# A decoder layer with product-key experts: one decoding of expert numbers, two turned tiles, a residual and two attention steps change places

## The chip, the cores and the metric

The kernel runs on all 8 cores of one Trainium2 chip (trn2), one program for all, each core with its own 64 of the 512 tokens. The time is the device time of the slowest core in microseconds; the lower the better.

## What is computed

One decoder layer with float32 inputs. The tokens are normalised and projected; one half of the heads does sparse attention (a compressed, a selected and a window part), the other half sliding-window attention with sinks; their output, projected by `w_out`, is added to the residual. Behind that stands the part where most of the time goes:

```
def peer_ffn(h, wq, keys, u, v):
    q = (h @ wq).reshape(B, T, PEER_HEADS, 2, PEER_DKEY // 2)
    s = jnp.einsum('bthcd,hcnd->bthcn', q, keys)
    s1, i1 = lax.top_k(s[..., 0, :], PEER_TOPK)
    s2, i2 = lax.top_k(s[..., 1, :], PEER_TOPK)
    cand = s1[..., :, None] + s2[..., None, :]
    cidx = i1[..., :, None] * PEER_NKEYS + i2[..., None, :]
    cs, ci = lax.top_k(cand, PEER_TOPK)
    eidx = take_along_axis(cidx, ci); gate = softmax(cs)
    act = gelu(einsum('cd,ced->ce', h, u[eidx]))
    return einsum('ce,ced->cd', gate * act, v[eidx])
```

Each token has 8 heads with 16 experts each out of 16384, and an expert is a row of `u` and a row of `v` with 1024 floats each. The output is normalised once more.

## The kernel before, in words

The 64 own tokens of a core are worked on in two waves of 32. With 4 heads side by side, 32 tokens fill the 128 partitions, so that a wave has 2 head groups and the core 4; a group has 16 experts for each partition, which makes 64 steps (`TILES`), called n below. For each step POOL issues one indirect DMA (L960), a gather of 128 rows of 8 KB, one row `u` and one row `v` side by side, which is 1.05 MB. It lands in one of nine slots: slots 4 to 8 lie in the tile `v_rows`, slots 0 to 3 in the tile `wo`, which holds the output projection's weights until both waves are projected. The first eight gathers use slots 4 to 7 alone, twice over: gathers 0 to 3 start as soon as their expert numbers are there, gather n of 4 to 7 waits until step n - 4 is mixed, gathers 8 to 11 wait until `out_made` tells that the second wave's output projection is done. The last four steps gather `u` and `v` apart.

A step is a chain over three engines: DVE multiplies the landed `u` rows with the normalised tokens and sums (`dot`, L1190, one instruction of 128x1024); ACT takes gelu (L840); DVE multiplies with the gate (`weights`, L1202); ACT spreads the weights on a diagonal (L845); PE adds weight times `v` rows into a PSUM bank (`mix`, L640, four matmuls, shown as eight records). The first mix of a wave is preceded by `start_mix` (L633), which puts the residual into that bank.

The expert numbers come from DVE. `route_first(i)` finds the best eight of each half and of their sums and decodes them (`decode(i, 0, 8)`, L1097 to L1119), `route_second(i)` does the same with the second eight (`decode(i, 8, TOPK)`, 9 instructions); gathers 1 to 7 need the first decoding, gathers 8 to 15 the second (semaphore `routed`). For head group 0 both stand ahead of step 0.

While this starts, the second wave's attention is not done yet. PE turns probabilities (`turn(n)`, L410) which DVE has scaled (`scale(n)`, L1062), ACT copies them out of PSUM (`keep_turned`, L740), PE weighs the values (`weigh(s)`, L429, `weigh_compressed`, L437), ACT copies the result (`keep_out`, L296), and PE projects it (`project_out`, L448). Also, PE makes the queries of the second head group (`peer_queries(0, 1)`, L594), ACT copies them (L814), PE turns them (L603), ACT copies again (L820), PE makes the scores (L611).

Every engine works strictly in the order in which the code issues; the places between the steps are written by hand with `if n == ...`. ACT's order around step 0 is: the copies of the turned tiles, the exponentials, `keep_queries`, `gate_exponentials`, an automatic load of the gelu table, then gelu of step 0. Behind the spread of step 1 come two `keep_out` of the second wave, which wait for `weigh_compressed(1)`, and only then the gelu of step 2.

Of the kernel before, what the change touches and what calls it, by code (L numbers as in the profile page):

```python
# [123 lines left out]
def program(nc, w, out):  # L124
# [174 lines left out]
    with ctx, nc.Block() as block:  # L299
# [54 lines left out]
        def _(pe):  # L354
# [49 lines left out]
            def turn(n):  # L404
                wave, kind, g, width = step_of(n)
                pe.wait_ge(S["scaled"], n + 1)
                if n >= 2:
                    pe.wait_ge(S["pT_kept"], n - 1)
                for c in range(width // P):
                    mm = pe.transpose(turned_ps(n)[:, c, :], probs[:, n % P_RING, c * P:(c + 1) * P], ident)  # L410
                mm.then_inc(S["p_turned"], 1)
# [187 lines left out]
            def turn_queries(wave, i):  # L599
                at = 2 * wave + i  # L600
                pe.wait_ge(S["pq_kept"], at + 1)
                for c in range(2):
                    mm = pe.transpose(ps[:, PQT_BANK[wave], c * P:(c + 1) * P], q_rows[:, c * P:(c + 1) * P], ident)  # L603
                mm.then_inc(S["pq_turned"], 1)
# [54 lines left out]
            turn(6)  # L659
            turn(7)  # L660
            weigh(3)
            peer_queries(0, 1)
            turn(8)
            turn(9)
            turn_queries(0, 1)
            peer_scores(0, 1)
            weigh(4)
            start_mix(0)
            turn(10)
            for n in range(TILES):  # L670
                mix(n)
                if n == 0:
                    turn(11)
                    weigh(5)
                    weigh_compressed(1)
                if n == 1:
                    pe.wait_ge(S["gated"], 1)
                    project_out(1, PAIRS)
                    project_out(1, PAIRS + 1)
                    project_out(1, PAIRS + 2)  # L680
                if n == 2:
                    project_out(1, PAIRS + 3)
                    project_out(1, 0)
                    project_out(1, 1)
                if n == 3:
                    project_out(1, 2)
                    project_out(1, 3)
                if n == 5:
                    turn_h(1)
                if n == 6:  # L690
                    peer_queries(1, 0)
                if n == 7:
                    sum_h(1)
                    turn_queries(1, 0)
                    peer_scores(1, 0)
                if n == 9:
                    send_h(1)
                if n == 11:
                    peer_queries(1, 1)
                if n == 12:  # L700
                    turn_queries(1, 1)
                    peer_scores(1, 1)
                if n == 15:
                    start_mix(1)
                if n == TILES // 2 + 3:
                    sum_f(0)
# [3 lines left out]
        def _(act):  # L710
# [148 lines left out]
            spread_h(0)  # L859
            keep_turned(6)  # L860
            keep_turned(7)
            exponentials(10)
            exponentials(11)
            keep_queries(1)
            keep_turned(8)
            keep_turned(9)
            keep_queries_turned(1)
            for n in range(TILES):
                tile(n)
# [126 lines left out]
        def _(dve):  # L996
# [163 lines left out]
            def route_second(i):  # L1160

                sc = ps[:, PS_BANK[i], 0:2 * NK].rearrange("p (c n) -> p c n", c=2)
                own_step.wait()
                for c in range(2):
                    own_step.add(dve.match_replace(rest[:, c, :], top[:, c, 0:8], sc[:, c, :], -3.0e38))
                own_step.wait()
                for c in range(2):
                    own_step.add(dve.max(top[:, c, 8:16], rest[:, c, :]))
                own_step.wait()
                for a3, b3 in ((0, 1), (1, 0), (1, 1)):  # L1170
                    candidates(a3, b3)
                for c in range(2):
                    own_step.add(dve.max_index(topi[:, c, 8:16], top[:, c, 8:16], rest[:, c, :]))
                own_step.wait()
                own_step.add(dve.match_replace(crest, best[:, 0:8], cand, -3.0e38))
                own_step.add(dve.tensor_copy(topf[:, :, 8:16], topi[:, :, 8:16]))
                own_step.wait()
                own_step.add(dve.max(best[:, 8:16], crest))
                own_step.wait()
                own_step.add(dve.max_index(besti[:, 8:16], best[:, 8:16], crest))  # L1180
                dve.tensor_scalar(gate[:, i, :], best[:, :], best[:, 0:1], None, ALU.subtract).then_inc(S["gated"], 1)
                own_step.wait()
                decode(i, 8, TOPK)

            def dot(n):

# [132 lines left out]
            for n in range(TILES):  # L1319
                if n == TILES // 2:  # L1320
                    dve.wait_ge(S["h_spread"], 4)
                dot(n)
                if n == 0:
                    scale(10)
                if n == 5:
                    add_residual(1)
                    square_h(1)
# [5 lines left out]
                    finish_h(1)  # L1333
                weights(n)
                if n == 0:
                    scale(11)
                if n == 8:
                    route_first(1)
                    route_second(1)
# [98 lines left out]
```

## Time and profile before

| | us |
|---|---|
| median of 3 runs | 314.99 (313.64 to 315.77) |
| the profiled execution | 315.25 |
| its span, slowest core (0) | 313.5 |
| spans of the 8 cores | 308.4 to 313.5 |
| bytes moved by DMA | 97.53 MB, mean 311 GB/s over the span |

The span is from a core's first to its last instruction; 1.75 us lie around it. Times below are microseconds from the span's start. An idle time in square brackets is that of the engine ahead of a row, with what ended it.

### The profile page before, as it was taken

Reading aid. Unit: us, or ns where it says so; the run is one execution under the profiler, and the core shown is the slowest. Engines: PE = TensorE matmul, PEld = TensorE weight load, DVE = VectorE, ACT = ScalarE, POOL = GpSimd, SP = SyncE. Lnnn points to the kernel's source line nnn. Section 1 sums busy time; section 2 is a strip of 40 time slices with the busy share of each in tenths; the row PEclk is TensorE's granted clock in tenths of the full one; section 3 lists DMA queues with packets and bytes.
Section 4 is the critical chain, followed back from the end, with each engine's and each line's share of the span. In section 5 each row is a group of like instructions: output and inputs, shape, how many; then the busy total and the mean of one; then the engine's idle time right before and its main releaser. Section 6 shows DMA issues by size and latency. Waiting matters only on the chain.

```text
span 313.5 us, 4301 instructions; the slowest of 8 cores (308.4 to 313.5 us)
## 1 busy us (share of the span) xinstructions
PE 185.0 (59%) x1524; PEld 95.8 (31%) x1524; DVE 178.2 (57%) x520; ACT 104.6 (33%) x259; POOL 112.4 (36%) x99
## 2 busy tenths in 40 slices
PE   7799999999997883814840654046332424233250
PEld 6578898455544550401310110001000000000010
DVE  1775570057379845687389878957435454535620
ACT  2767063249324531211360331063212142211210
POOL 0100404415045047422250686076545453355000
PEclk9798899999997996765995555555555555555555
DMA  6999999989997989999999999999999999999950
GB/s 176 290 321 330 341 334 312 336 289 347 326 349 231 291 281 312 331 348 340 337 338 337 344 326 330 344 327 321 343 331 344 332 344 335 338 328 335 315 195 17
DMA packets 15317, 97.53 MB, mean 311 GB/s; under 512 B 1712, under 2 KB 2240, under 8 KB 6464
## 3 DMA queue, kind: packets, MB, share of 16 engines
q0 software_dynamic: 9824, 67.12, 64.3%
q1 hardware_dynamic: 5472, 30.14, 29.7%
q8 instruction: 12, 0.20, 0.2%
q14 instruction: 9, 0.07, 0.1%
HBM read 96.99 MB, written 0.26 MB: 310 GB/s over the span
## 4 chain that ended last, share of the span: by engine, by line
DMA 39%; PE 37%; DVE 10%; ACT 4%; issue 4%; POOL 3%; SPq 1%; POOLq 0%; ACTq 0%; DVEq 0%
DMA wo<-in_uv,expert 28%; DMA wo<-in_uv,tail 6%; PE ps L594 5%; PE ps L640 4%; DMA v_rows<-in_uv,expert 3%; PE ps L376 3%; PE ps L368 3%; PE ps L377 3%; PE ps L484 2%; DMA r<-in_xT 2%; DVE wo L1190 2%; PE ps L491 2%; PE ps L401 2%; PE ps L627 2%; PE ps L448 2%
## 5 line engine op out<-in xcount | busy, mean ns | idle before, releaser
L640 PE MATMUL ps<-v_rows,rstd_b 128*32 128x256 f32 x304 | 37.0, 575 | 60.1 <-ACT rstd_b L845 59.5
L960 POOL DMA_INDIRECT v_rows<-in_uv,expert x36 | 44.2, 1229 | 58.9 <-PE ps L640 44.8
L1190 DVE CUSTOM_DVE_ANT_0 v_rows<-v_rows,r 128x1024 f32<-128x1024 f32 x38 | 46.5, 1222 | 24.3 <-DMA v_rows<-in_uv,expert 24.3
L640 PE MATMUL ps<-wo,rstd_b 128*32 128x256 f32 x208 | 26.8, 606 | 51.3 <-ACT rstd_b L845 50.2
L840 ACT ACTIVATE act_out<-act_in,stat 128x1 f32<-128x1 f32 x64 | 18.9, 295 | 112.5 <-DVE act_in L1190 112.5
L960 POOL DMA_INDIRECT wo<-in_uv,expert x24 | 32.6, 1358 | 35.7 <-PE ps L640 32.2
L1190 DVE CUSTOM_DVE_ANT_0 wo<-wo,r 128x1024 f32<-128x1024 f32 x26 | 31.8, 1222 | 15.1 <-DMA wo<-in_uv,expert 15.1
L640 PEld LDWEIGHTS ps<-v_rows,rstd_b 128*32 128x32 f32 x304 | 7.6, 132 | 86.7 <-ACT rstd_b L845 84.7
L1202 DVE SCALAR_TENSOR_TENSOR wgt<-act_out,rgsum,gate 128x1 f32<-128x1 f32 x64 | 14.0, 219 | 31.4 <-ACT act_out L840 31.3
L845 ACT ACTIVATE rstd_b<-own,wgt 128x32 f32<-128x32 f32 x64 | 20.6, 321 | 20.4 <-DVE wgt L1202 20.4
L640 PEld LDWEIGHTS ps<-wo,rstd_b 128*32 128x32 f32 x208 | 5.2, 136 | 72.4 <-ACT rstd_b L845 68.2
L594 PE MATMUL ps<-r 128*32 128x256 f32 x256 | 17.2, 429 | 1.3 <-issue 1.3
L376 PE MATMUL ps<-x_lo,k_hi 128*128 128x512 f32 (+1 forms) x40 | 15.9, 405 | 0.0
L377 PE MATMUL ps<-x_hi,k_lo 128*128 128x512 f32 (+1 forms) x40 | 15.7, 401 | 0.0
L368 PE MATMUL ps<-x_hi,k_hi 128*128 128x512 f32 (+1 forms) x40 | 11.8, 412 | 3.1 <-ACT x_hi L750 3.1
L594 PEld LDWEIGHTS ps<-r 128*32 128x32 f32 x256 | 9.7, 125 | 8.8 <-issue 4.9
L727 ACT ACTIVATE r<-r,nmin 128x512 f32<-128x512 f32 (+1 forms) x12 | 7.7, 643 | 9.1 <-DVE nmin L1040 9.1
L898 POOL TENSOR_TENSOR stat<-stat,half 128x1 f32<-128x1 f32 x4 | 2.3, 567 | 22.8 <-DVE stat L1026 22.7
L386 PE MATMUL ps<-v_hi,x_hi 128*128 128x256 f32 (+2 forms) x32 | 9.9, 310 | 0.0
L387 PE MATMUL ps<-v_lo,x_hi 128*128 128x256 f32 (+2 forms) x32 | 9.5, 298 | 0.0
L368 PEld LDWEIGHTS ps<-x_hi,k_hi 128*128 128x128 f32 x40 | 7.9, 212 | 5.2 <-ACT x_hi L750 3.8
L388 PE MATMUL ps<-v_hi,x_lo 128*128 128x256 f32 (+2 forms) x32 | 9.5, 297 | 0.0
(183 smaller groups left out, 338.2 us busy)
## 6 DMA issues: line engine op xcount, KB each, us to landing
r<-in_wq SPq DMA_DIRECT2D x4, 2048.0 KB, 21.1
r<-in_w_q SPq DMA_DIRECT2D x8, 512.0 KB, 13.1
r<-in_w SPq DMA_DIRECT2D x2, 2048.0 KB, 16.7
wo<-in_w_out SPq DMA_DIRECT2D x1, 4096.0 KB, 18.3
r<-in_xT SPq DMA_DIRECT2D x8, 256.0 KB, 7.3
k_raw<-in_w_k SPq DMA_DIRECT2D x3, 512.0 KB, 8.9
r<-in_w_v SPq DMA_DIRECT2D x1, 1376.0 KB, 15.1
keys<-in_keys SPq DMA_DIRECT2D x1, 1024.0 KB, 17.1
```

What stands on the lines that cost most here:

```text
L368: pe.matmul(dst, k_hi[:, n % 2, k, :], x_hi[:, k, cols], start=(k == 0), stop=False)
L376: pe.matmul(dst, k_hi[:, n % 2, b, :], x_lo[:, b, cols], start=False, stop=False)
L377: mm = pe.matmul(dst, k_lo[:, n % 2, b, :], x_hi[:, b, cols], start=False, stop=(b == KD - 1))
L386: pe.matmul(dst, x_hi[:, k, ts], v_hi[:, k, 0:width], start=(k == 0), stop=False)
L387: pe.matmul(dst, x_hi[:, k, ts], v_lo[:, k, 0:width], start=False, stop=False)
L594: mm = pe.matmul(ps[hh * WT:(hh + 1) * WT, PQ_BANK[wave], 0:256], hT[:, b, c * WT:(c + 1) * WT], wq[2 * i + hh // 2][:, 2 * c + b, hh % 2 ...
L640: mm = pe.matmul(ps[c * WT:(c + 1) * WT, MIX_BANK[wave], 0:QUARTER], spread[:, n % 4, :], v_part(n)[:, c * QUARTER:(c + 1) * QUARTER], sta ...
L840: act.activation(act_out[:, n:n + 1], act_in[:, n:n + 1], ACT.Gelu_apprx_tanh, scale=stat[:, col:col + 1]).then_inc(S["geluded"], 1)
L845: act.activation(spread[:, n % 4, :], diag, ACT.Copy, scale=wgt[:, n:n + 1]).then_inc(S["spread_set"], 1)
L960: pool.indirect_dma_start(rows, None, table, bass.IndirectOffsetOnAxis(ap=at, axis=0)).then_inc(got, 16)
L1190: dve.tensor_tensor_reduce(u_part(n), u_part(n), h_reps[n // (TILES // 2)], 1.0, 0.0, ALU.mult, ALU.add, act_in[:, n:n + 1]).then_inc(S["d ...
L1202: dve.scalar_tensor_tensor(out=wgt[:, cols], in0=act_out[:, cols], scalar=rgsum[:, i:i + 1], in1=gate[:, i, s:s + BATCH], op0=ALU.mult, op ...
```

## The change

No instruction is added or taken away. On DVE, `decode(0, 8, TOPK)` leaves its place ahead of the first dot and goes behind the first weights, and the two scalings 10 and 11 stand together ahead of it. On PE, `turn(8)` and `turn(9)` go ahead of `peer_queries(0, 1)`; `start_mix(0)` goes ahead of the scores; `turn(10)` goes behind the first mix; `weigh(5)` and `weigh_compressed(1)` go behind the second mix. On ACT, the copies of turned tiles 8 and 9 go ahead of exponentials 10 and 11.

```diff
@@ PE
             weigh(3)
-            peer_queries(0, 1)
             turn(8)
             turn(9)
+            peer_queries(0, 1)
             turn_queries(0, 1)
+            start_mix(0)
             peer_scores(0, 1)
             weigh(4)
-            start_mix(0)
-            turn(10)
             for n in range(TILES):
                 mix(n)
                 if n == 0:
+                    turn(10)
                     turn(11)
+                if n == 1:
                     weigh(5)
                     weigh_compressed(1)
-                if n == 1:
                     pe.wait_ge(S["gated"], 1)
@@ ACT
             keep_turned(7)
+            keep_turned(8)
+            keep_turned(9)
             exponentials(10)
             exponentials(11)
             keep_queries(1)
-            keep_turned(8)
-            keep_turned(9)
             keep_queries_turned(1)
@@ DVE, route_second
                 own_step.wait()
-                decode(i, 8, TOPK)
+                if i:
+                    decode(i, 8, TOPK)
@@ DVE, the steps
                 dot(n)
-                if n == 0:
-                    scale(10)
@@
                 weights(n)
                 if n == 0:
+                    scale(10)
                     scale(11)
+                    decode(0, 8, TOPK)
```

What this does to the orders is shown at three places. In the changed kernel all lines of DVE's steps have a number higher by one (L1191 for L1190, L1203 for L1202). First DVE, around the dot of step 0 (`v_rows,act_in`). Before, from the last instructions of the decoding (`hot`, `picked`, `expert`):

```order
L1114 TENSOR_TENSOR hot<-hot,topf 128x256
L1116 TENSOR_REDUCE picked<-hot 128x16
L1119 SCALAR_TENSOR_TENSOR expert<-picked 128x8
L1190 ISA v_rows,act_in<-v_rows,r 128x1024
L1190 ISA act_in 128x1
L1054 TENSOR_SCALAR rsum<-sums 128x1
L1056 RECIPROCAL rsum<-rsum 128x1
L1062 TENSOR_SCALAR r<-r,rsum,gsig 128x512
L1198 RECIPROCAL rgsum<-gsum 128x1
L1202 SCALAR_TENSOR_TENSOR wgt<-act_out,rgsum,gate 128x1
```

and now, from the gate's subtraction (L1181) on:

```order
L1181 TENSOR_SCALAR gate<-best 128x16
L1191 ISA v_rows,act_in<-v_rows,r 128x1024
L1191 ISA act_in 128x1
L1199 RECIPROCAL rgsum<-gsum 128x1
L1203 SCALAR_TENSOR_TENSOR wgt<-act_out,rgsum,gate 128x1
L1054 TENSOR_SCALAR rsum<-sums 128x1
L1056 RECIPROCAL rsum<-rsum 128x1
L1062 TENSOR_SCALAR r<-r,rsum,gsig 128x512
L1054 TENSOR_SCALAR rsum<-sums 128x1
L1056 RECIPROCAL rsum<-rsum 128x1
L1062 TENSOR_SCALAR r<-r,rsum,gsig 128x512
```

The dot has nothing of the decoding ahead of it, the weights (`wgt`) have no scaling ahead of them, and the decoding (from L1097) stands behind both scalings. Second, DVE ahead of the dot of step 1. Before:

```order
L1198 RECIPROCAL rgsum<-gsum 128x1
L1202 SCALAR_TENSOR_TENSOR wgt<-act_out,rgsum,gate 128x1
L1054 TENSOR_SCALAR rsum<-sums 128x1
L1056 RECIPROCAL rsum<-rsum 128x1
L1062 TENSOR_SCALAR r<-r,rsum,gsig 128x512
L1190 ISA v_rows,act_in<-v_rows,r 128x1024
```

and now:

```order
L1103 TENSOR_TENSOR abf<-ab 128x16
L1110 TENSOR_TENSOR hot<-abf,own 128x256
L1114 TENSOR_TENSOR hot<-hot,topf 128x256
L1116 TENSOR_REDUCE picked<-hot 128x16
L1119 SCALAR_TENSOR_TENSOR expert<-picked 128x8
L1191 ISA v_rows,act_in<-v_rows,r 128x1024
L1191 ISA act_in 128x1
```

Before, one scaling stands between the weights of step 0 and the dot of step 1; now the end of the decoding stands directly ahead of that dot. Third, PE from `peer_queries(0, 1)` (L594) to the mixes (L640). Before, from row `ps<-r` on:

```order
L594 MATMUL ps<-r 32x256 x32
L410 MATMUL ps<-small,r 128x128 x8
L603 MATMUL ps<-small,q_rows 128x128 x2
L611 MATMUL ps<-keys,q_peer 32x128 x8
L429 MATMUL ps<-v_rows,vals 64x128 x8
L633 MATMUL ps<-own,small 128x256
L410 MATMUL ps<-small,r 128x128 x4
L640 MATMUL ps<-v_rows,rstd_b 32x256 x4
L410 MATMUL ps<-small,r 128x128 x4
L429 MATMUL ps<-v_rows,vals 64x128 x8
L437 MATMUL ps<-r,vc 64x128 x2
L640 MATMUL ps<-v_rows,rstd_b 32x256 x4
```

and now, the same stretch:

```order
L410 MATMUL ps<-small,r 128x128 x8
L594 MATMUL ps<-r 32x256 x32
L603 MATMUL ps<-small,q_rows 128x128 x2
L633 MATMUL ps<-own,small 128x256
L611 MATMUL ps<-keys,q_peer 32x128 x8
L429 MATMUL ps<-v_rows,vals 64x128 x8
L640 MATMUL ps<-v_rows,rstd_b 32x256 x4
L410 MATMUL ps<-small,r 128x128 x8
L640 MATMUL ps<-v_rows,rstd_b 32x256 x4
L429 MATMUL ps<-v_rows,vals 64x128 x8
L437 MATMUL ps<-r,vc 64x128 x2
L448 MATMUL ps<-wo,x_own 32x256 x12
```

Two turned tiles (eight transposes, L410) moved ahead of the queries, the residual (L633) ahead of the scores (L611), the turn of tile 10 behind the first mix, and the weighing (L429, L437) behind the second mix.

## Rows read from the trace of the kernel before

**Rows 1.** the page, 40 slices of 7.84 us: busy tenths of the DMA engines

```profile
DMA  6999999989997989999999999999999999999950
```

**Rows 2.** the page, chain that ended last, by line

```profile
DMA wo<-in_uv,expert 28%; DMA wo<-in_uv,tail 6%; PE ps L594 5%; PE ps L640 4%; DMA v_rows<-in_uv,expert 3%; PE ps L376 3%; PE ps L368 3%; PE ps L377 3%; PE ps L484 2%; DMA r<-in_xT 2%; DVE wo L1190 2%; PE ps L491 2%; PE ps L401 2%; PE ps L627 2%; PE ps L448 2%
```

**Rows 3.** windows, core 0: length, busy by engine, PEclk, DMA share, GB/s

```profile
96.00:98.00 2.00, 0.66 (x8) 0.42 (x8) 1.90 (x7) 0.47 (x2) 1.02 (x2) 1.00 0.58 81
100.00:102.00 2.00, 2.00 (x24) 1.28 (x20) 1.90 (x10) 0.00 (x0) 0.79 (x1) 0.50 1.04 324
110.00:112.00 2.00, 1.84 (x28) 1.20 (x28) 1.23 (x2) 0.96 (x5) 0.57 (x1) 1.00 0.79 283
112.00:114.00 2.00, 2.00 (x40) 1.41 (x40) 1.16 (x4) 0.72 (x3) 0.94 (x1) 1.00 0.77 131
150.00:300.00 150.00, 57.43 (x495) 13.59 (x494) 91.61 (x256) 42.41 (x121) 67.64 (x51) 0.55 0.99 334
```

**Rows 4.** timeline, POOL, core 0, gathers 4 to 8 (start, length)

```profile
109.20 1.37 POOL L960 DMA_INDIRECT v_rows<-in_uv,expert  x1 [8.42 <-PE ps L640]
112.49 0.94 POOL L960 DMA_INDIRECT v_rows<-in_uv,expert  x1 [1.92 <-PE ps L640]
114.31 1.02 POOL L960 DMA_INDIRECT v_rows<-in_uv,expert  x1 [0.87 <-PE ps L640]
116.44 0.95 POOL L960 DMA_INDIRECT v_rows<-in_uv,expert  x1 [1.12 <-PE ps L640]
117.81 1.57 POOL L960 DMA_INDIRECT wo<-in_uv,expert  x1 [0.42 <-issue]
```

**Rows 5.** timeline of DVE on core 0, decoding, dots and first weights

```profile
102.12 0.17 DVE L1097 TENSOR_SCALAR ab<-besti 128x8 uint32<-128x8 uint32 x1
...
104.23 1.23 DVE L1190 CUSTOM_DVE_ANT_0 v_rows<-v_rows,r 128x1024 f32<-128x1024 f32 x1
...
107.56 0.22 DVE L1202 SCALAR_TENSOR_TENSOR wgt<-act_out,rgsum,gate 128x1 f32<-128x1 f32 x1 [1.17 <-ACT act_out L840]
...
108.53 1.22 DVE L1190 CUSTOM_DVE_ANT_0 v_rows<-v_rows,r 128x1024 f32<-128x1024 f32 x1
...
110.99 1.22 DVE L1190 CUSTOM_DVE_ANT_0 v_rows<-v_rows,r 128x1024 f32<-128x1024 f32 x1 [0.43 <-DMA v_rows<-in_uv,expert]
...
117.33 1.23 DVE L1190 CUSTOM_DVE_ANT_0 v_rows<-v_rows,r 128x1024 f32<-128x1024 f32 x1 [2.24 <-DMA v_rows<-in_uv,expert]
...
120.97 1.22 DVE L1190 CUSTOM_DVE_ANT_0 v_rows<-v_rows,r 128x1024 f32<-128x1024 f32 x1 [1.82 <-DMA v_rows<-in_uv,expert]
...
130.88 1.22 DVE L1190 CUSTOM_DVE_ANT_0 wo<-wo,r 128x1024 f32<-128x1024 f32 x1
```

**Rows 6.** timeline of ACT on core 0

```profile
105.15 0.39 ACT L820 COPY q_peer<-ps 128x256 f32<-128x256 f32 x1
...
105.85 1.28 ACT L840 ACT_TABLE_LOAD   x1
...
111.67 0.43 ACT L296 COPY x_own<-ps 128x128 f32<-128x128 f32 x2 [0.75 <-PE ps L437]
112.25 0.29 ACT L840 ACTIVATE act_out<-act_in,stat 128x1 f32<-128x1 f32 x1 [0.15 <-DVE act_in L1190]
```

**Rows 7.** timeline of PE on core 0

```profile
86.94 3.66 PE L594 MATMUL ps<-r 128*32 128x256 f32 x64
...
98.22 5.35 PE L594 MATMUL ps<-r 128*32 128x256 f32 x64 [1.26 <-issue]
...
110.16 1.09 PE L429 MATMUL ps<-v_rows,vals 128*64 128x128 f32 x16 [0.68 <-ACT v_rows L740]
...
112.08 1.50 PE L448 MATMUL ps<-wo,x_own 128*32 128x256 f32 x24
```

**Rows 8.** timeline of core 6: turn ahead of mix 0, gather 4

```profile
104.47 0.66 PE L410 MATMUL ps<-small,r 128*128 128x128 f32 x4 [1.48 <-DVE r L1062]
...
106.09 1.45 POOL L960 DMA_INDIRECT v_rows<-in_uv,expert  x1 [7.19 <-PE ps L640]
```

## The prediction

> **What bounds the kernel now.** I read the page's slices first, then the windows, then the timelines of POOL, DVE, ACT and PE around the change. The DMA engines are busy nine tenths or more in nearly every slice from the second on, and the two weakest slices that matter, the 13th (94 to 102 us) and the 15th (110 to 118 us), are those around the change [rows 1]. Behind them nothing is free: from 150 to 300 us the DMA share is 0.99 at 334 GB/s [rows 3], so that a gather of 1.05 MB takes 1.05 / 0.334 = 3.1 us of the queue. The chain that ended last is mostly gathers, with 28, 6 and 3% on their rows [rows 2]. So a microsecond that DVE or PE saves is worth nothing by itself; what counts is whether the gathers' queue runs dry while it fills, which is decided before about 125 us. Time lost there is not made up later, and time won there reaches the end in full.
>
> Where does it run dry? Between 96 and 98 us the share is 0.58, as the weights have landed and the first gathers start; the change moves nothing ahead of them, since their expert numbers come from the first decoding. From 110 to 112 it is 0.79 and from 112 to 114 it is 0.77 [rows 3]: 0.42 + 0.46 = 0.88 us idle. POOL had waited 8.42 us for mix 0 before it issued gather 4 at 109.20 [rows 4]. Its data was awaited by the dot at 117.33 [rows 5]. That idle time, 0.9 us, is all that an earlier mix 0 can win on core 0.
>
> **The change part by part. Mix 0 comes earlier.** On core 0 the dot of step 0 at 104.23 is not what is late: decoding starts at 102.12 [rows 5], so it takes 104.23 - 102.12 = 2.11 us, but ACT copies the turned queries at 105.15 and the gelu table loads from 105.85 for 1.28 us [rows 6], to 107.13, when that dot is long over. What delays that copy are tiles 8 and 9, turned by PE and copied by ACT just ahead of it; in the new order they are done before the queries. The turn of the queries then follows their first copy directly, which I put at 0.7 us earlier (bounds: 0 if the queries' matmuls start later by what the turns take, 1.1 if both turns go out of the way whole; the 8.42 us wait is far above either). Gelu, weights, spread and mix follow as now, so gather 4 is issued at about 108.5 instead of 109.20. On core 6 the picture differs: the first mix stands behind the turn of tile 10, which waited 1.48 us for DVE's scaling [rows 8], and the scaling stands behind the dot behind the decoding. There both go, and gather 4, now at 106.09, comes about 2 us earlier (2.11 for the decoding at most, as the table is loaded by then).
>
> **The second dot comes later.** Behind the weights of step 0 stand two scalings and the decoding. The weights start at 107.56 and the next dot at 108.53 [rows 5], with one scaling between; less 0.13 for the weights a scaling is 0.84 us. With weights 0 at 106.9: 106.9 + 0.1 + 2 x 0.84 + 2.11 = 110.8 for dot 1, against 108.53. A dot reaches the issue of its gather in 114.31 - 110.99 = 3.3 us [rows 4, 5]. So gather 5 goes at 114.1 against 112.49 [rows 4], 1.6 us later.
>
> **The third gelu comes later still.** The wait is new: gelu of step 2 stands on ACT behind the two `keep_out`, these wait for `weigh_compressed(1)`, and PE now does that behind mix 1. From the start of weigh(5) at 110.16 [rows 7] to the `keep_out` at 111.67 [rows 6] it is 1.5 us, and gelu of step 2 starts at 112.25. Behind that waiting gelu stand all later spreads, and behind these the mixes and POOL's gathers. Mix 1 would end at 113.8; then 1.5 to the `keep_out`, 0.6 to gelu 2, which gives 115.9. From gelu 2 at 112.25 to gather 6 at 114.31 it is 2.1 us, and mix 2 must now also let 1.50 us of projection [rows 7] pass, of which most lies beside gelu, weights and spread: 115.9 + 2.1 = 118.0, 3.7 later than now. Gather 7 follows with the next projection at about 120.1 (116.44 now), and gather 8, which waits for the whole projection, at 121.5 (117.81 now) [rows 4]. The decoding's later end (110.8) delays nothing, as gather 8 needs it only at 121.
>
> **What of it reaches the queue.** A late issue costs nothing while earlier gathers still move. The slack now, from issue to dot: gather 4 117.33 - 109.20 = 8.1 us (that queue ran dry), gather 5 120.97 - 112.49 = 8.5, gather 8 130.88 - 117.81 = 13.1 [rows 4, 5]. What a gather takes alone no row shows. From below it is 3.1, its data alone; from above 8.1. From the 8.1 I take off 0.4, since this issue took 1.37 and the others about 0.95 [rows 4], and 0.7, since at a share of 0.78 the tail of gather 3 was still moving: 7.0. Then gather 5 lands at 114.1 + 7.0 = 121.1, where it now is awaited to 120.97, a loss of 0.1. With (120.97 - 117.33) = 3.6 us for each next one at this stage, gather 6 lands now at 124.6, and then at 118.0 + 7.0 = 125.0, or behind gather 5 at 124.7: 0.4 late, to which the unevenness of 16 queues, of which some end early, adds what I put at 0.2. Gather 7, at 120.1 + 7.0 = 127.1, is behind gather 6 anyway, and gather 8 (121.5 + 7.0 = 128.5) has over 2 us to spare. Sum on core 0: 0.6 us slower, as the 0.9 that gather 4 could win is taken again by gathers 5 and 6. At 3.1 us each all is hidden and 0.9 is won; at 8.1, gather 5 lands at 122.2, gather 6 at 126.1 against 124.6, which costs 1.5 us. On core 6, and cores of its kind, gather 5 starts from 2 us earlier and loses nothing; but the time is that of the slowest core, now core 0.
>
> The profiled execution took 315.25 us, 0.3 above the median of 314.99, so the sum gives 315.9 for it and 315.6 against the median. By the Trainium skill (DMA: Bandwidth & Descriptors, section Anatomy of one DMA — SWDGE (gpsimd) path) a transfer issued from GpSimd costs about 2 us and its bytes at 436 GB/s, an estimate of 4.4 us for such a gather. By that rule no gather would be late and the sum would be 315.0 - 0.9 = 314.1; the trace's 8.1 us of a gather whose queue had idle time speaks against it.
>
> **Rivals.** First, slower: the queue runs dry once more, at gather 6. The mechanism is the order of `weigh(5)` behind mix 1 with the `keep_out` ahead of gelu 2 on ACT; it decides once a gather alone needs more than about 6.6 us (124.6 - 118.0). For it speaks that all eight gathers use four slots, so that at most four are under way; against it, that even in the weakest window with the first gathers moving the share is still 0.77 [rows 3]. It costs 1.5 us at 8.1, and if the whole lateness of 3.7 us came through it would be 318.7. I put this case at 316.5 to 318.7.
>
> Second, faster: PE's clock stays up. `peer_queries` takes 5.35 us from 98.22 after 1.26 us of idleness, where its twin for the first head group took 3.66 [rows 7], and the granted clock was 0.50 from 100 to 102 [rows 3], the lower level of 1.2 GHz, after a window with PE busy for 0.66 of 2 us. The turns of tiles 8 and 9 now fill that idleness. If the clock stays at 2.4 GHz, the queries end 1.7 us earlier and gather 4 goes at 106.8, gather 5 at 112.4 as now, gather 6 at 116.3, to land by 123.3 at 7.0 us, before it is due. The gain is the 0.9 us: 314.1. Against it: part of that idleness is no wait that a row shows, and more than 0.9 can't be won. By the Trainium skill (TensorE: Matmul & The Clock Gate, section HAM oscillation — how this bites in real kernels) waits between bursts of matmuls throttle PE again and joining the bursts avoids it, which would give this same 314.1; the fall of the clock behind the idle stretch agrees.
>
> Third, the change does not do what it says where it matters: core 0's table load, and not the dot, sets mix 0, and gathers 5 and later are covered. Then nothing moves beyond 0.3 us: 315.0.
>
> **How the numbers follow.** Chances: the forecast of 315.6 0.4, slower 0.2, faster 0.2, no effect 0.15, something else 0.05. The range takes in the bounds and the spread of the runs: 314.99 - 0.9 and 0.7 below it for 313.4, and 314.99 + 1.5 with 1.2 for part of the 3.7 above it for 317.7. About 1%, 3.1 us, is what a measurement here can tell from no change. Faster by more would need three times the idle time there is: 0.03. Slower by more needs nearly all of the 3.7 us: 0.07. The rest is 0.9.
>
> **What would show it.** In the profile after, dot 0 of core 0 comes right behind the gate's subtraction or the landing, gather 4 at 107 to 108.7, dot 1 at about 110.8, gelu 2 directly behind the `keep_out`, gathers 6 to 8 later by 2 to 4 us, and a DMA share below 1 somewhere from 113 to 121 us instead of from 110 to 114. From 150 us on the share stays 0.99. I am wrong if gather 6 is not later, or if its lateness costs nothing though it is, or if the time moves by more than 2 us.

## The result, and the profile after

| kernel | median us | ratio to before, 95% interval |
|---|---|---|
| before, beside it | 315.77 | |
| changed | 318.22 (317.97 to 321.64) | 1.011 [1.0072, 1.0147] |

The changed kernel is slower, by a little over 1%. One of the five executions of the kernel before, at 326.12 us, was in a slower state, and since all ratios here are taken from fast executions alone, 1.011 is not the quotient of the two medians. Two more comparisons of the same code, in other jobs, gave 1.0203 [1.0165, 1.0241] and 1.0139 [1.0113, 1.0165], so the loss is 1.1 to 2.0%. Its profiled execution took 318.77 us with a span of 316.9 on core 0, against 315.25 and 313.5.

The page's slices of DMA busy time first, each 7.92 us long:

```profile
DMA  6999999999989967999999989999999999999960
```

The 12th slice (87 to 95 us) holds the weakness at the start of the gathers that stood in the 13th before. The 15th and 16th (111 to 127 us) read 6 and 7; before, they read 8 and 9 [rows 1]. The windows on core 0 (length, busy time by engine with PE first, granted clock, DMA share, GB/s) place it:

```profile
96.00:98.00 2.00, 2.00 (x41) 1.23 (x43) 1.93 (x12) 2.00 (x6) 1.39 (x3) 1.00 0.79 201
...
108.00:112.00 4.00, 1.53 (x14) 0.72 (x16) 2.81 (x7) 0.62 (x2) 0.14 (x1) 0.60 0.98 340
112.00:116.00 4.00, 3.54 (x34) 2.24 (x34) 1.22 (x2) 0.95 (x4) 0.81 (x1) 0.50 0.56 201
116.00:120.00 4.00, 4.00 (x47) 2.13 (x43) 2.67 (x7) 1.24 (x4) 0.95 (x1) 0.54 0.45 178
120.00:124.00 4.00, 3.03 (x48) 1.26 (x37) 1.31 (x7) 0.62 (x2) 1.95 (x3) 0.81 0.81 268
150.00:300.00 150.00, 63.24 (x494) 15.19 (x490) 90.57 (x254) 42.33 (x121) 63.81 (x52) 0.52 0.99 332
```

Idle time of the queue is (1 - 0.56) x 4 = 1.8 us from 112 to 116, (1 - 0.45) x 4 = 2.2 from 116 to 120, and 0.8 from 120 to 124, in sum 4.7 us. Before it was 0.9 from 110 to 114 [rows 3], which is 3.8 less. From 150 us on the share is 0.99 as before: nothing is given back. The granted clock is the second thing to see: 0.60, 0.50, 0.54, where it was 1.00 from 110 to 114 [rows 3]. The gathers on POOL, among them gather 0 at 93.49 and 4 to 8:

```profile
93.49 0.95 POOL L960 DMA_INDIRECT v_rows<-in_uv,expert  x1 [1.10 <-DVE expert L1149]
...
105.97 1.07 POOL L960 DMA_INDIRECT v_rows<-in_uv,expert  x1 [7.10 <-PE ps L640]
111.86 0.95 POOL L960 DMA_INDIRECT v_rows<-in_uv,expert  x1 [4.82 <-PE ps L640]
118.47 0.95 POOL L960 DMA_INDIRECT v_rows<-in_uv,expert  x1 [5.67 <-PE ps L640]
121.14 0.95 POOL L960 DMA_INDIRECT v_rows<-in_uv,expert  x1 [1.72 <-PE ps L640]
122.69 0.97 POOL L960 DMA_INDIRECT wo<-in_uv,expert  x1 [0.60 <-issue]
```

This execution issued gather 0 1.9 us earlier than that of before did (93.49 against 95.41 in the profile of before), ahead of all that the change moves, so times are compared from gather 0 on. Counted so, the span grew from 313.5 - 95.4 = 218.1 us to 316.9 - 93.5 = 223.4, by 5.3 and not by 3.4: the early start hid 1.9 us. Of the 5.3, 3.8 are the idle time above. Gather 4 came after 12.5 us (13.8 before), gather 5 after 18.4 (17.1), gather 6 after 25.0 (18.9), gather 7 after 27.7 (21.0), gather 8 after 29.2 (22.4) [rows 4]. DVE has the landings, where a dot waited for one, and the dots of steps 0 to 2:

```profile
101.00 1.22 DVE L1191 CUSTOM_DVE_ANT_0 v_rows<-v_rows,r 128x1024 f32<-128x1024 f32 x1 [0.72 <-DMA v_rows<-in_uv,expert]
...
104.30 0.22 DVE L1203 SCALAR_TENSOR_TENSOR wgt<-act_out,rgsum,gate 128x1 f32<-128x1 f32 x1 [1.52 <-ACT act_out L840]
...
108.25 1.23 DVE L1191 CUSTOM_DVE_ANT_0 v_rows<-v_rows,r 128x1024 f32<-128x1024 f32 x1
...
109.98 1.22 DVE L1191 CUSTOM_DVE_ANT_0 v_rows<-v_rows,r 128x1024 f32<-128x1024 f32 x1
...
119.07 1.23 DVE L1191 CUSTOM_DVE_ANT_0 v_rows<-v_rows,r 128x1024 f32<-128x1024 f32 x1 [0.60 <-DMA v_rows<-in_uv,expert]
...
121.95 0.42 DVE L1268 TENSOR_TENSOR own<-own,ps 128x256 f32<-128x256 f32 x1 [1.65 <-PE ps L448]
...
123.98 1.24 DVE L1191 CUSTOM_DVE_ANT_0 v_rows<-v_rows,r 128x1024 f32<-128x1024 f32 x1 [1.01 <-DMA v_rows<-in_uv,expert]
...
129.31 1.22 DVE L1191 CUSTOM_DVE_ANT_0 v_rows<-v_rows,r 128x1024 f32<-128x1024 f32 x1 [3.50 <-DMA v_rows<-in_uv,expert]
```

Dot 0 (101.00) waits for its landing, dot 1 (108.25) directly follows the decoding, and dot 5 waits 0.60 us at 119.07; then comes gather 6, awaited until 123.98, and gather 7, awaited for 3.50 us until 129.31. The same dots 6 and 7 before:

```profile
124.43 1.23 DVE L1190 CUSTOM_DVE_ANT_0 v_rows<-v_rows,r 128x1024 f32<-128x1024 f32 x1 [1.30 <-DMA v_rows<-in_uv,expert]
...
127.80 1.23 DVE L1190 CUSTOM_DVE_ANT_0 v_rows<-v_rows,r 128x1024 f32<-128x1024 f32 x1 [1.55 <-DMA v_rows<-in_uv,expert]
```

From gather 0 on, the landing of gather 5 is awaited until 25.6 us in both kernels (120.97 before [rows 5], 119.07 now). Gather 6 is awaited until 30.5 instead of 29.0, and gather 7 until 35.8 instead of 32.4. So the loss enters with gather 6 and mostly with gather 7.

The 128x256 row at 121.95 is a wait that I had not named: the residual of the second wave, on DVE between dot 5 and weights 5, now stands 1.65 us for PE's projection. ACT and PE show why gathers 6 and 7 left late:

```profile
102.60 1.28 ACT L840 ACT_TABLE_LOAD   x1
...
109.51 0.30 ACT L840 ACTIVATE act_out<-act_in,stat 128x1 f32<-128x1 f32 x1 [1.87 <-DVE act_in L1191]
...
114.12 0.43 ACT L296 COPY x_own<-ps 128x128 f32<-128x128 f32 x2 [3.71 <-PE ps L437]
114.44 0.31 ACT L840 ACTIVATE act_out<-act_in,stat 128x1 f32<-128x1 f32 x1
115.04 0.32 ACT L845 ACTIVATE rstd_b<-own,wgt 128x32 f32<-128x32 f32 x1 [0.29 <-DVE wgt L1203]
```

```profile
95.99 2.84 PE L594 MATMUL ps<-r 128*32 128x256 f32 x48
...
105.60 1.42 PE L410 MATMUL ps<-small,r 128*128 128x128 f32 x8
110.47 1.08 PE L640 MATMUL ps<-v_rows,rstd_b 128*32 128x256 f32 x8 [3.46 <-ACT rstd_b L845]
111.48 1.98 PE L429 MATMUL ps<-v_rows,vals 128*64 128x128 f32 x16
113.39 0.69 PE L437 MATMUL ps<-r,vc 32*64 32x128 f32 x4
114.54 2.79 PE L448 MATMUL ps<-wo,x_own 128*32 128x256 f32 x24 [0.46 <-ACT x_own L296]
117.07 1.11 PE L640 MATMUL ps<-v_rows,rstd_b 128*32 128x256 f32 x8
117.92 2.39 PE L448 MATMUL ps<-wo,x_own 128*32 128x256 f32 x24
```

Gelu of step 1 runs at 109.51, the `keep_out` only at 114.12 after 3.71 us of waiting, gelu of step 2 right behind it at 114.44 (112.25 before [rows 6]), though its dot had run at 109.98. On PE, mix 1 at 110.47 follows 3.46 us of idleness, and from there the same work takes longer: the weighing 1.98 (1.09 before), three blocks of the projection 2.79 and then 2.39 (1.50 before) [rows 7].

What mix 2 waits for last is on PE itself. Its spread on ACT is done at 115.04 + 0.32 = 115.4, but mix 2 starts at 117.07, without idle time ahead of it, directly behind the three blocks of the projection that started at 114.54. The `keep_out` thus hands the lateness on twice: to gelu 2 on ACT, and to the projection on PE, which is the later of the two by 1.7 us.

### The profile page after: what moved, and what is told of

It reads as the page before. It is cut to its first block, busy times and chain, and to the rows that moved or that the text cites. A ratio compares the mean times of both kernels' runs of the same rounds, so it can differ in the third digit from the quotient of the medians.

```text
span 316.9 us, 4301 instructions; the slowest of 8 cores (312.4 to 316.9 us)
## 1 busy us (share of the span) xinstructions
PE 190.6 (60%) x1524; PEld 97.5 (31%) x1524; DVE 178.1 (56%) x520; ACT 104.6 (33%) x259; POOL 107.1 (34%) x99
## 4 chain that ended last, share of the span: by engine, by line
DMA 41%; PE 31%; DVE 15%; ACT 5%; issue 4%; POOL 2%; SPq 1%; POOLq 0%; ACTq 0%; DVEq 0%
DMA wo<-in_uv,expert 23%; DMA r<-in_wq 8%; PE ps L594 6%; DMA wo<-in_uv,tail 6%; PE ps L640 4%; DVE v_rows L1191 4%; DVE wo L1191 3%; PE ps L368 3%; PE ps L376 3%; PE ps L377 3%; PE ps L484 2%; ACT act_out L840 2%; DMA v_rows<-in_uv,expert 2%; DMA r<-in_xT 2%; PE ps L627 2%
## 5 line engine op out<-in xcount | busy, mean ns | idle before, releaser
L640 PE MATMUL ps<-v_rows,rstd_b 128*32 128x256 f32 x304 | 38.1, 586 | 59.4 <-ACT rstd_b L845 53.8
L1191 DVE CUSTOM_DVE_ANT_0 v_rows<-v_rows,r 128x1024 f32<-128x1024 f32 x38 | 46.5, 1223 | 20.5 <-DMA v_rows<-in_uv,expert 20.5
L640 PE MATMUL ps<-wo,rstd_b 128*32 128x256 f32 x208 | 27.1, 612 | 48.9 <-ACT rstd_b L845 48.4
L840 ACT ACTIVATE act_out<-act_in,stat 128x1 f32<-128x1 f32 x64 | 18.9, 295 | 109.4 <-DVE act_in L1191 109.4
L960 POOL DMA_INDIRECT wo<-in_uv,expert x24 | 30.0, 1248 | 35.7 <-PE ps L640 32.2
L1191 DVE CUSTOM_DVE_ANT_0 wo<-wo,r 128x1024 f32<-128x1024 f32 x26 | 31.8, 1223 | 14.2 <-DMA wo<-in_uv,expert 14.1
L640 PEld LDWEIGHTS ps<-v_rows,rstd_b 128*32 128x32 f32 x304 | 8.3, 135 | 86.0 <-ACT rstd_b L845 78.5
L1203 DVE SCALAR_TENSOR_TENSOR wgt<-act_out,rgsum,gate 128x1 f32<-128x1 f32 x64 | 14.1, 220 | 35.7 <-ACT act_out L840 35.6
L640 PEld LDWEIGHTS ps<-wo,rstd_b 128*32 128x32 f32 x208 | 5.2, 137 | 70.2 <-ACT rstd_b L845 66.8
L594 PE MATMUL ps<-r 128*32 128x256 f32 x256 | 19.6, 432 | 3.1 <-issue 2.8
L594 PEld LDWEIGHTS ps<-r 128*32 128x32 f32 x256 | 10.6, 123 | 11.9 <-issue 7.8
L448 PE MATMUL ps<-wo,x_own 128*32 128x256 f32 x128 | 10.9, 476 | 0.5 <-ACT x_own L296 0.5
## 6 DMA issues: line engine op xcount, KB each, us to landing
r<-in_w SPq DMA_DIRECT2D x2, 2048.0 KB, 17.1
wo<-in_w_out SPq DMA_DIRECT2D x1, 4096.0 KB, 19.6
keys<-in_keys SPq DMA_DIRECT2D x1, 1024.0 KB, 18.7
```

Source lines behind the costliest of these rows:

```text
L448: mm = pe.matmul(ps[c * WT:(c + 1) * WT, OUT_BANK, 0:QUARTER], oT[:, b, wave_tokens(wave)], wo[:, b, c * QUARTER:(c + 1) * QUARTER], start ...
L594: mm = pe.matmul(ps[hh * WT:(hh + 1) * WT, PQ_BANK[wave], 0:256], hT[:, b, c * WT:(c + 1) * WT], wq[2 * i + hh // 2][:, 2 * c + b, hh % 2 ...
L640: mm = pe.matmul(ps[c * WT:(c + 1) * WT, MIX_BANK[wave], 0:QUARTER], spread[:, n % 4, :], v_part(n)[:, c * QUARTER:(c + 1) * QUARTER], sta ...
L840: act.activation(act_out[:, n:n + 1], act_in[:, n:n + 1], ACT.Gelu_apprx_tanh, scale=stat[:, col:col + 1]).then_inc(S["geluded"], 1)
L960: pool.indirect_dma_start(rows, None, table, bass.IndirectOffsetOnAxis(ap=at, axis=0)).then_inc(got, 16)
L1191: dve.tensor_tensor_reduce(u_part(n), u_part(n), h_reps[n // (TILES // 2)], 1.0, 0.0, ALU.mult, ALU.add, act_in[:, n:n + 1]).then_inc(S["d ...
```

## The experiments

Three explanations stood at the start. **Order**: gelu 2 waits for the `keep_out`, and that for the weighing behind mix 1. **Decoding**: dot 1 stands behind the decoding. **Clock**: PE, idle for 3.46 us ahead of mix 1, runs what follows at a granted clock of about 0.5. A fourth, **joint**, was formed after the first four runs: the decoding makes mix 1 late, and only what hangs on mix 1 hands this on. All ratios are to the kernel before on the same chip and come with their 95% interval; gather times are counted from gather 0, on core 0 of the profiled execution. The queue's share is the DMA share from 104 to 128 us on core 0, where before has 0.96 and the changed kernel 0.78. Core 0 is one core and not always the slowest, so the two last columns tell of the mechanism and the ratio of the time; gather 0 itself left between 93 and 98 us on this core, from run to run.

| run | edit | ratio | gathers 4, 5, 6 | share |
|---|---|---|---|---|
| (before) | | 1 | 13.8, 17.1, 18.9 | 0.96 |
| (changed) | | 1.011 [1.0072, 1.0147] | 12.5, 18.4, 25.0 | 0.78 |
| e1 | weighing back | 1.004 [1.0009, 1.0071] | 11.1, 16.6, 18.4 | 0.99 |
| e2 | decoding back | 1.0021 [1.0002, 1.004] | 12.1, 15.5, 19.3 | 1.00 |
| e3 | 12 matmuls ahead of mix 1 | 1.0077 [1.0049, 1.0105] | see e10 | see e10 |
| e4 | both back | 0.9997 [0.9975, 1.0019] | 12.1, 17.9, 20.7 | 0.94 |
| e5 | changed, again | 1.0203 [1.0165, 1.0241] | 12.3, 18.3, 24.9 | 0.79 |
| e6 | decoding alone | 1.0038 [1.0023, 1.0053] | 12.5, 17.6, 20.5 | 0.97 |
| e7 | weighing alone | 1.0008 [0.9991, 1.0025] | 12.6, 15.3, 19.1 | 0.98 |
| e8 | weighing back, decoding later | 0.9999 [0.9985, 1.0013] | 12.3, 16.4, 19.6 | 0.99 |
| e9 | changed, third time | 1.0139 [1.0113, 1.0165] | 12.1, 18.1, 24.7 | 0.80 |
| e10 | as e3, beside e9 | 1.0074 [1.0049, 1.01] | 12.2, 17.7, 21.5 | 0.92 |
| e11 | keep_out one step later | 1.0059 [1.0035, 1.0083] | 12.1, 18.1, 21.1 | 0.92 |
| e12 | decoding and weighing alone | 1.0111 [1.0084, 1.0137] | 12.4, 17.5, 24.2 | 0.87 |

e1 to e4 shared one job and chip, e5 to e8 another, e9 to e12 a third. e10 is the kernel of e3, and its profile is the one read.

**e1, the weighing back ahead of mix 1.**

```diff
                 if n == 0:
                     turn(10)
                     turn(11)
+                    weigh(5)
+                    weigh_compressed(1)
                 if n == 1:
-                    weigh(5)
-                    weigh_compressed(1)
```

> The changed kernel with weigh(5) and weigh_compressed(1) back ahead of mix 1; the decoding stays ahead of dot 1. Order theory (what hurts is that gelu of step 2 waits on ACT for the keep_out, which wait for the weighing behind mix 1): PE does the weighing while it waits for mix 1, gelu 2 no longer waits, gather 6 goes within 5.5 us of dot 1 (it took 10.2 in the changed kernel), and the ratio to before falls from 1.011 to 1.000 to 1.004. Decoding theory (what hurts is dot 1 behind the decoding): gathers 5 to 8 stay late and the ratio stays at 1.008 or more.

Gather 6 left 18.4 us after gather 0 and not 25.0, and the ratio is 1.004. That is what the order theory wanted, at the upper end of what it allowed. The decoding theory by itself is not dead (gather 5 still left 16.6 to 18.2 us after gather 0, by core), but it does not carry the whole. In the same job the kernel with both edits back (e4) had 0.9997, so the decoding's place is a candidate for the 0.4% that is left here.

**e2, the decoding back ahead of dot 0.**

```diff
-                if i:
-                    decode(i, 8, TOPK)
+                decode(i, 8, TOPK)
...
                     scale(11)
-                    decode(0, 8, TOPK)
```

> The changed kernel with the decoding back ahead of dot 0; the weighing stays behind mix 1. Decoding theory: ratio 0.998 to 1.002. Order theory: mix 1 is about 2 us earlier, but gelu 2 still waits for keep_out behind it; about half of the loss stays, ratio 1.003 to 1.007. Clock theory (the 3.5 us of idle PE ahead of mix 1 halve its clock, and the halved clock makes the late part twice as long): without the idle time the clock stays at 1.00 to 116 us, and the ratio is 1.003 or less.

1.0021: just outside what the decoding theory allowed at its top, less than the order theory wanted, and within the clock theory. Undoing either edit takes most of the loss away. So the two are not costs that add up. The clock theory's other half failed: on core 4, the slowest of this run, PE still stood idle 1.48 us ahead of mix 1, and from 112 to 120 us the clock was at 0.58 and 0.56. Gather 6 left 22.2 us after gather 0 there, later than the 19.3 of core 0.

```profile
111.82 0.64 PE L640 MATMUL ps<-v_rows,rstd_b 128*32 128x256 f32 x8 [1.48 <-ACT rstd_b L845]
```

```profile
112.00:116.00 4.00, 3.54 (x36) 2.10 (x32) 1.77 (x4) 0.91 (x4) 1.78 (x1) 0.58 0.98 334
116.00:120.00 4.00, 4.00 (x48) 2.24 (x44) 2.27 (x5) 0.65 (x3) 0.85 (x1) 0.56 0.92 303
```

**e3, work for the idle PE.**

```diff
                     turn(10)
                     turn(11)
+                    for _ in range(12):
+                        pe.matmul(ps[:, 7, 0:P], ident, ident, start=True, stop=True)
```

> The changed kernel with 12 extra matmuls of 128x128 (identity by identity into bank 7, which nothing reads then) between the turn of tile 11 and mix 1. Clock theory: the granted clock stays at 1.00 until about 118 us, weigh(5) takes 1.1 us and not 1.98, three blocks of the projection 1.5 and not 2.8, gather 6 goes 2 us earlier, and the ratio falls to 1.003 to 1.007. Order and decoding theories: 1.009 to 1.013, as only order counts.

1.0077 is below 1.011, but the intervals overlap, and the changed kernel was not in the same job. It decides nothing by itself; e10 repeats it.

**e4, both back.** The edits of e1 and e2 together.

> The changed kernel with both back: decoding ahead of dot 0, weighing ahead of mix 1. What stays are the two turned tiles ahead of the second queries, the residual ahead of the scores, the turn of tile 10 behind mix 0. All theories: gather 4 0.7 to 2 us earlier than before, gathers 5 and 6 no later, the idle time of the queue from 100 to 125 us not above that of before, ratio 0.996 to 1.000. If it is above 1.004, the part that hurts is one of those three.

0.9997: the two turned tiles, the residual and the turn of tile 10 behind mix 0 neither win nor lose anything that can be measured. Gather 4 was earlier, as forecast, and it was worth nothing. On core 0 gathers 5 and 6 went later than before (17.9 and 20.7 against 17.1 and 18.9), which I had not expected and which stays unexplained.

**e5, the changed kernel again.**

> The changed kernel once more, beside the parts alone on one chip. All theories: ratio 1.007 to 1.015, gathers 6 to 8 from 25 us after gather 0 on, the queue idle for 4 us or more from 100 to 130 us.

The gathers came as expected, the ratio was larger than expected, 1.0203. The same code loses 1.1% beside one set of runs and 2.0% beside another; what makes the difference was not settled. Comparisons below are within one job.

**e6, the decoding alone,** on the kernel before: behind weights and scalings of step 0, all else in place.

```diff
-                decode(i, 8, TOPK)
+                if i:
+                    decode(i, 8, TOPK)
...
                 if n == 0:
                     scale(11)
+                    decode(0, 8, TOPK)
```

> The kernel before, with the decoding of the second eight moved behind the weights and both scalings of step 0, and nothing else. Joint theory (formed from the first four runs: the decoding makes mix 1 late, and only because the weighing and the keep_out stand behind mix 1 is that lateness handed on to gathers 6 to 8): gather 5 is 1.5 to 2 us late, gathers 6 to 8 at most 1 us, ratio 1.000 to 1.004. Decoding theory: 1.008 or more.

**e7, the weighing alone,** on the kernel before.

```diff
                 if n == 0:
                     turn(11)
-                    weigh(5)
-                    weigh_compressed(1)
                 if n == 1:
+                    weigh(5)
+                    weigh_compressed(1)
```

> The kernel before, with weigh(5) and weigh_compressed(1) moved behind mix 1, and nothing else. Joint theory: mix 1 is about 0.6 us earlier, as it waits no longer for the weighing, gelu 2 waits for the keep_out until about 1.5 us behind mix 1, gather 6 is 1 to 2 us late, ratio 1.000 to 1.004, and the sum of this and the decoding alone stays under the 1.011 of both. Order theory by itself: 1.006 or more.

1.0038 and 1.0008. Added they make 1.0046; the changed kernel beside them had 1.0203. Each alone leaves gather 6 at 20.5 and 19.1 us, both together at 24.9. By the ratios the joint theory holds and the two single ones fall: a late mix 1 costs 0.4% while nothing hangs on it, something hanging on mix 1 costs nothing measurable while mix 1 is early, and both together cost 2.0%. In the gathers of core 0 it was less exact: with the decoding alone gather 5 was only 0.5 us later than before, and gather 6 1.6 us, where 1.5 to 2 and at most 1 had been expected.

**e8, a version that keeps the move but not the harm.** The weighing as in e1, and the decoding behind the weights of step 1:

```diff
                     scale(11)
-                    decode(0, 8, TOPK)
+                if n == 1:
+                    decode(0, 8, TOPK)
```

> The changed kernel with the weighing back ahead of mix 1 and the decoding one step later, behind the weights of step 1. Joint theory: dot 1 follows the scalings, gather 5 is no later than before, dot 2 waits for the decoding (2.1 us) but has been waiting for its landing anyway, ratio 0.996 to 1.001. Decoding theory as an added cost wherever it stands behind a weights: 1.004 or more.

0.9999. Behind the weights of step 1 the decoding costs nothing that can be measured. That dot 2 waits for its landing anyway did not come: on core 0 it followed the decoding directly, at 114.04, 16.5 us after gather 0 (15.6 before), and this small lateness did not reach the time. The version also wins nothing, so this is no version that beats the kernel before.

**e9 and e10, the changed kernel and the filler side by side.**

> The changed kernel a third time, as the measure for the other three on their chip. All theories: ratio 1.008 to 1.023.

> The changed kernel with the 12 extra matmuls ahead of mix 1, now beside the changed kernel itself. Clock theory: the projection behind mix 1 takes 1.5 us for three blocks and not 2.8, gather 6 is 3 us earlier than in the changed kernel of this job, and the time is at least 0.3% below it. Order alone: no difference in time beyond 0.1%, though the matmuls run faster.

PE on core 2, the slowest of both, in the changed kernel (e9) and its windows:

```profile
115.30 1.08 PE L640 MATMUL ps<-v_rows,rstd_b 128*32 128x256 f32 x8 [3.55 <-ACT rstd_b L845]
116.31 1.98 PE L429 MATMUL ps<-v_rows,vals 128*64 128x128 f32 x16
...
119.36 2.79 PE L448 MATMUL ps<-wo,x_own 128*32 128x256 f32 x24 [0.46 <-ACT x_own L296]
```

```profile
112.00:116.00 4.00, 0.70 (x8) 0.20 (x8) 3.54 (x9) 0.99 (x3) 0.00 (x0) 0.76 0.96 324
116.00:120.00 4.00, 3.54 (x32) 2.33 (x32) 0.42 (x4) 0.76 (x4) 0.95 (x1) 0.50 0.42 154
```

The same with the 12 extra matmuls (e10):

```profile
111.39 2.84 PE L675 MATMUL ps<-small 128*128 128x128 f32 x24
115.10 0.64 PE L640 MATMUL ps<-v_rows,rstd_b 128*32 128x256 f32 x8 [0.87 <-ACT rstd_b L847]
115.67 1.09 PE L429 MATMUL ps<-v_rows,vals 128*64 128x128 f32 x16
...
117.59 1.50 PE L448 MATMUL ps<-wo,x_own 128*32 128x256 f32 x24 [0.46 <-ACT x_own L296]
```

```profile
112.00:116.00 4.00, 3.13 (x34) 2.53 (x35) 3.41 (x8) 0.79 (x3) 0.00 (x0) 1.00 1.02 326
116.00:120.00 4.00, 3.54 (x66) 2.51 (x64) 1.80 (x5) 1.43 (x6) 1.14 (x2) 1.00 0.64 219
```

The filler (111.39, 2.84 us) takes the idle time from 3.55 to 0.87 us, and the clock stays at 1.00. The weighing falls from 1.98 to 1.09 us, the projection from 2.79 to 1.50, and mix 1 does not come later against gather 0 (115.30 - 98.40 = 16.9, 115.10 - 98.16 = 16.9). Gather 6 goes 3.2 us earlier on this core (24.9 after gather 0 to 21.7). Median 320.19 against 322.48, 0.7% less. The intervals of the two ratios, 1.0139 and 1.0074, do not overlap. So about half of the loss of this job goes with the clock, and the explanation by order alone falls. The other half is there although the clock was kept up.

**e11, the keep_out one step later on ACT,** and the projection's first blocks with it on PE, behind mix 2. Weighing and decoding stay as changed.

```diff
                     weigh_compressed(1)
                     pe.wait_ge(S["gated"], 1)
+                if n == 2:
                     project_out(1, PAIRS)
                     project_out(1, PAIRS + 1)
                     project_out(1, PAIRS + 2)
-                if n == 2:
                     project_out(1, PAIRS + 3)
@@ ACT
-                if n == 1:
+                if n == 2:
                     act.wait_ge(S["attended"], 2)
```

> The changed kernel with the two keep_out one step later on ACT (behind the spread of step 2) and all of the projection's first blocks behind mix 2. The decoding still stands ahead of dot 1 and the weighing behind mix 1. If gelu 2 waiting for the keep_out is the link by which the lateness is handed on: gather 6 goes 2.5 us or more earlier than in the changed kernel, and its time is at least 0.4% below it. If the decoding's place alone or PE's clock carries it: within 0.2% of the changed kernel.

ACT on core 1, the slowest, shows gelu 1, gelu 2 and the `keep_out`:

```profile
113.72 0.29 ACT L840 ACTIVATE act_out<-act_in,stat 128x1 f32<-128x1 f32 x1 [1.97 <-DVE act_in L1191]
...
115.45 0.29 ACT L840 ACTIVATE act_out<-act_in,stat 128x1 f32<-128x1 f32 x1 [0.82 <-DVE act_in L1191]
...
117.88 0.43 ACT L296 COPY x_own<-ps 128x128 f32<-128x128 f32 x2 [1.53 <-PE ps L437]
```

PE on the same core, from the weighing to the projection:

```profile
115.25 1.97 PE L429 MATMUL ps<-v_rows,vals 128*64 128x128 f32 x16
117.14 0.69 PE L437 MATMUL ps<-r,vc 32*64 32x128 f32 x4
117.77 1.08 PE L640 MATMUL ps<-v_rows,rstd_b 128*32 128x256 f32 x8
```

Gelu 2 (115.45) waits 0.82 us for its dot and no longer for the `keep_out`, which now comes behind it at 117.88. Mix 2 (117.77) has the weighing ahead of it and no longer the projection. Gather 6 goes 3.6 us earlier on core 0 (24.7 to 21.1), although the weighing is slow as before (1.97). Median 320.30 against 322.48, with ratios whose intervals do not overlap. So what stands behind the `keep_out`, gelu 2 on ACT and the projection ahead of mix 2 on PE, is the link by which the late mix 1 is handed on. The run moved both at once and does not tell them apart. By the trace of the changed kernel the projection is the one that mix 2 waited for last, and freeing gelu 2 alone would have won nothing there; no run shows either by itself.

**e12, the two edits alone on the kernel before.** The diffs of e6 and e7 together.

> The kernel before with two edits only, the decoding behind the scalings of step 0 and the weighing behind mix 1; the two turned tiles, the residual and the turn of tile 10 stay as before. Joint theory: the loss of the changed kernel is there with these two alone, ratio within 0.3% of that of the changed kernel of this job, above 1.008. If the other moves (an earlier mix 0 with a longer idle PE behind it) are needed for it: ratio at most 1.006.

1.0111 against 1.0139 for the whole change, within the 0.3% and above 1.008, though their intervals overlap. PE on core 0:

```profile
113.58 1.08 PE L640 MATMUL ps<-v_rows,rstd_b 128*32 128x256 f32 x8 [3.47 <-ACT rstd_b L845]
114.60 1.98 PE L429 MATMUL ps<-v_rows,vals 128*64 128x128 f32 x16
...
117.65 2.79 PE L448 MATMUL ps<-wo,x_own 128*32 128x256 f32 x24 [0.46 <-ACT x_own L296]
```

The pattern is complete with these two edits: mix 1 late (behind 3.47 us of idleness in the trace), then 1.98 and 2.79. Gather 6 left 24.2 us after gather 0.

## Why the prediction was wrong

It was wrong: it forecast 315.6 us, 0.6 above the kernel before, with 317.7 as the upper end; the median is 318.22 and the ratio above 1 clear of its interval. The step that failed is the way from mix 1 to gather 6, and to gather 7 behind it, in which PE's work stood with durations read at a clock of 1.00. The slower rival, at 0.2, was the case that came.

- **What bounds the kernel** held. The share is 0.99 behind 150 us before and after, and most of the lost time is idle time of the queue between 112 and 124 us.
- **Mix 0 earlier** came, but the reason given for it is not borne out. Gather 4 came 1.3 us earlier against gather 0 on core 0, where I had 0.7. But e7, in which everything up to mix 0 stands as before, has 12.6 on this core and not 13.8, so most of the 1.3 is the one profiled execution of the kernel before. And e12, which leaves the turned tiles and the residual in their old places, has 12.4, against 12.1 of the changed kernel beside it (e9): those moves are worth 0.3 us there. That the direction came out was in part luck. An earlier gather 4 was worth nothing in e4.
- **The second dot** held: scalings and decoding from 104.44 to 108.25 are 3.8 us (2 x 0.84 + 2.11 = 3.8), and gather 5 left 18.4 us after gather 0 against a forecast of 114.1 - 95.4 = 18.7.
- **The third gelu** was right as an order and wrong in size. I had gather 6 at 118.0 - 95.4 = 22.6 us after gather 0; it left at 25.0. Mix 1 ended at 111.55, 18.1 after gather 0 (forecast 113.8 - 95.4 = 18.4). From there to gelu 2 it took 2.9 us and not 1.5 + 0.6 = 2.1, as the weighing ran 1.98. From gelu 2 to gather 6 it took 118.47 - 114.44 = 4.0 us and not 2.1, and this is the term that failed most: the 1.50 us of projection, of which I let most lie beside gelu, weights and spread, took 2.79 at a clock of 0.50, so that mix 2 started 1.7 us behind the end of its spread. The forecast had named PE's idleness ahead of the queries, but not the longer one that the late dot 1 makes ahead of mix 1. With the filler the same order put gather 6 at 21.5 on core 0, 1.1 below my number, and took away half of the loss.
- **What of it reaches the queue** held for gather 5 and failed behind it. I had gather 5 land at 121.1 - 95.4 = 25.7 us after gather 0, and it was awaited until 25.6. Its time from issue to dot, 119.07 - 111.86 = 7.2 us, bears out the 7.0 that I chose; gather 6 took 123.98 - 118.47 = 5.5, gather 7 129.31 - 121.14 = 8.2. Gather 6 landed at 30.5 where I had 125.0 - 95.4 = 29.6, since it left 2.4 us later than I had it. Gather 7, which I had at no cost, left 3.0 us later than forecast (27.7 against 120.1 - 95.4 = 24.7) and landed at 35.8 against 127.1 - 95.4 = 31.7. By then the queue was half empty: a share of 0.45 from 116 to 120. I forecast 0.6 us of loss; the idle time grew by 3.8. The 0.2 in that sum for uneven queues is a term that no run shows. Of the DMA rule of the Trainium skill (DMA: Bandwidth & Descriptors, Anatomy of one DMA — SWDGE (gpsimd) path), whose estimate was 4.4 us, the trace's 5.5, 7.2 and 8.2 are all above it, and its consequence, that no gather would be late, did not come.
- **The faster rival** had its first link right and not its end: in the trace after, PE has no idle time between the turned tiles and the queries (95.99), and the clock is 1.00 from 96 to 98. The clock fell later: to 0.81 or 0.82 from 100 to 108, and to 0.50, its lower level, from 110 to 116. The rule of the Trainium skill that went with it (TensorE: Matmul & The Clock Gate, HAM oscillation — how this bites in real kernels) agrees with e10, where filled waiting kept the clock up, but it worked against the change: what mattered was the new gap and not the closed one.
- **The slower rival** said that it decides once a gather alone takes more than 6.6 us. Gather 6 took 5.5 and was late all the same, since it left later. That its upper price of 318.7 is what the profiled execution took (318.77) is luck: the loss from gather 0 on was 5.3 us, more than the 3.7 of the rival, and the early start hid part of it.
- A wait that no part named: the residual behind dot 5, 1.65 us for the projection. It delayed weights 5; what it cost was not tested by itself.

## What to carry to other kernels

When a queue bound by transfers is filled through a chain of in-order engines, price an edit gather by gather and not by the step that gets faster: here gather 4 left 1.3 us earlier and gather 6, two later, 6 us later. Two moves that cost 0.4% and nothing measurable alone cost 2.0% together, in the same job; try them alone and together before keeping both. If a move puts an idle stretch ahead of matmuls, work out the sum also with what stands behind it at the lower clock, above all if a copy and a transfer wait for it. And when several waits end in one instruction, take from the trace which ends last: here it was PE's own projection and not the gelu on ACT.

## What was unexpected about the hardware

In e9, on core 2, with PE busy for 0.70 of the 4 us from 112 on, the granted clock was 0.76, and it was then 0.50 from 116 to 120 while PE was busy for 3.54 of 4 us: here the price of the gap was paid behind it, by work that others wait for. Twelve matmuls whose result nobody reads made the kernel 0.7% faster than the same one without them. And gathers of the same size, 128 rows of 8 KB, were awaited for 7.2, 5.5 and 8.2 us from their issue (gathers 5, 6 and 7 of the changed kernel), though at the steady rate the data of one takes 3.1 us [rows 3]. From 111.86 to 118.47 us no gather was issued behind gather 5, and the queue's share was 0.56 from 112 to 116 and 0.45 from 116 to 120.
